# Squares of an RMS norm summed in pairs by GpSimd before the column sum

**Trace summary.** How to read it: one execution, slowest core, us unless ns; L and a number is a source line. 1 busy time by engine, 2 the same in 40 slices (tenths; PEclk the granted TensorE clock), 3 DMA queues, 4 the chain that set the end, 5 groups by cost and what they waited for, 6 DMA issues and landing times.

```text
span 1639.0 us, 22821 instructions; the slowest of 8 cores (1636.5 to 1639.0 us)
## 1 busy us (share of the span) xinstructions
PE 1583.4 (97%) x7520; PEld 733.2 (45%) x7672; DVE 1068.5 (65%) x1705; ACT 605.9 (37%) x1079; POOL 84.0 (5%) x110
## 2 busy tenths in 40 slices
PE   5999999999999999999899999999999999999996
PEld 1444444444444444444454545444444444444442
DVE  3776657877779987674534333316777777777767
ACT  3211133322222222455566666673332222222243
POOL 0000000121200000000000000010000000000000
PEclk9999999999999999999999999999999999999998
DMA  9521314221313131102100000050321313132105
GB/s 210 129 39 20 58 39 64 38 73 25 53 22 58 35 52 24 26 1 42 36 11 1 11 2 1 1 91 1 65 40 26 52 26 49 30 44 34 27 1 206
DMA packets 28802, 72.18 MB, mean 44 GB/s; under 512 B 1744, under 2 KB 3024, under 8 KB 27664
## 3 DMA queue, kind: packets, MB, share of 16 engines
q0 software_dynamic: 24960, 47.78, 18.7%
q1 hardware_dynamic: 3728, 22.94, 4.2%
HBM read 108.27 MB, written 8.39 MB: 71 GB/s over the span
## 4 chain that ended last, share of the span: by engine, by line
PE 94%; DVE 2%; ACT 1%; DMA 1%; issue 1%; SPq 0%; DVEq 0%; ACTq 0%
PE ps L301 76%; PE ps L994 4%; PE ps L967 3%; PE ps L996 3%; PE ps L966 3%; PE ps L328 2%; PE ps L452 1%; PE ps L920 1%; DMA sb_h<-xT 1%; DMA sb_E<-sb_W 0%; DVE sb_h L348 0%; ACT sb_E L988 0%; ACT sb_sq L319 0%; DVE sb_A L348 0%; ACT sb_sq L1002 0%
## 5 line engine op out<-in xcount | busy, mean ns | idle before, releaser
L301 PE MATMUL ps<-sb_A,sb_W 128*128 128x512 bf16 x3752 | 847.4, 379 | 4.2
L301 PEld LDWEIGHTS ps<-sb_A,sb_W 128*128 128x128 bf16 x3832 | 374.9, 98 | 451.9
L301 PE MATMUL ps<-sb_B,sb_W 128*128 128x512 bf16 x1634 | 384.8, 379 | 1.6
L365 DVE TENSOR_TENSOR sb_h<-ps,sb_h 128x512 f32<-128x512 f32 x384 | 259.8, 687 | 66.8 <-PE ps L301 64.3
L600 DVE SCALAR_TENSOR_TENSOR sb_E<-sb_Dg,sb_cst,sb_E 128x512 f32<-128x512 f32 x352 | 265.1, 753 | 38.2 <-DVE sb_E L600 1.8
L301 PEld LDWEIGHTS ps<-sb_B,sb_W 128*128 128x128 bf16 x1664 | 162.8, 98 | 196.3 <-issue 0.2
L605 ACT ACTIVATE sb_E<-sb_E,sb_cst 128x512 f32<-128x512 f32 x176 | 127.2, 723 | 333.6 <-DVE sb_E L600 333.4
L590 ACT COPY sb_Dg<-ps 128x512 f32<-128x512 f32 x176 | 103.0, 585 | 253.8 <-PE ps L301 247.8
L596 DVE TENSOR_SCALAR sb_E<-sb_Dg,sb_cst 128x512 f32<-128x512 f32 x176 | 87.2, 495 | 139.3 <-ACT sb_Dg L590 138.8
L892 DVE CAST sb_B<-ps 128x512 bf16<-128x512 f32 x90 | 62.2, 691 | 126.7 <-PE ps L301 74.7
L319 ACT ACTIVATE sb_sq<-sb_h 128x1024 bf16<-128x1024 f32 x80 | 83.9, 1054 | 129.5 <-DVE sb_h L365 100.0
(11 more groups left out here) (79 smaller groups left out, 793.4 us busy)
## 6 DMA issues: line engine op xcount, KB each, us to landing
sb_W<-w_up POOLq DMA_DIRECT2D x44, 512.0 KB, 5.4
sb_W<-w_down POOLq DMA_DIRECT2D x10, 1024.0 KB, 11.2
sb_W<-w_in POOLq DMA_DIRECT2D x8, 768.0 KB, 8.8
sb_h<-xT SPq DMA_DIRECT2D x3, 2048.0 KB, 12.3
outT<-sb_h SPq DMA_DIRECT2D x3, 2048.0 KB, 7.3
sb_h<-xT SPq DMA_DIRECT2D x4, 512.0 KB, 8.4
sb_W<-w_out POOLq DMA_DIRECT2D x1, 2048.0 KB, 16.6
sb_W<-w_o POOLq DMA_DIRECT2D x8, 256.0 KB, 10.5
```

What stands on the lines that cost most here:

```text
L301: ins = e.matmul(banks[bank][:, :], l, r, start=(i == 0), stop=(i == n - 1))
L365: add("dve", lambda e: e.tensor_tensor(out=hv.ap, in0=banks[bank][:, :], in1=hv.ap, op=ALU.add), r=[PS[bank], hv], w=[hv])
```

**Starting point.**

- time, median of 3 runs: 1641.02 us (1640.37 to 1691.46)
- profiled execution: 1640.71 us, span of its slowest core 1639.0 us
- TensorE matmul busy: 1583.4 us, 97% of the span, 7520 instructions
- VectorE busy: 1068.5 us, 65%
- ScalarE busy: 605.9 us, 37%
- GpSimd busy: 84.0 us, 5%, 110 instructions
- chain of waits that ended last: PE 94%, DVE 2%, ACT 1%, DMA 1%, issue 1%
- column sums of norms, L328: 177 recorded
- squares of h, L319: 80 passes of 128x1024, mean 1054 ns
- residual additions, L365: 384, mean 687 ns
- scalings into A, L348: 96, mean 745 ns

**Computes.**

```python
def rms_norm(x, g):
    xf = x.astype(jnp.float32)
    y = xf * lax.rsqrt(jnp.mean(xf * xf, axis=-1, keepdims=True) + EPS)
    return (y * g.astype(jnp.float32)).astype(x.dtype)

for layer in range(DEPTH):
    hn = rms_norm(h, attn_norm[layer])
    h = h + (short_conv_mixer(hn, ...) if layer < N_A else mla_attention(hn, ...))
    h = h + conv_ffn(rms_norm(h, ffn_norm[layer]), ...)
    if layer == N_A - 1:
        kv = shared_kv(h, ...)          # begins with a norm of h
return rms_norm(h, final_norm)
```

**Modification.** On chosen tiles ScalarE writes the squares of two chunks in float32 to the buffer E (`sq2`), GpSimd adds the two halves into one bfloat16 chunk, and TensorE does one column sum for the pair. The sums come later: one in the tile, after group 6, and three in the next tile, after groups 0, 1 and 3; the Ln and Exp follow group 3 in place of group 1, and the eight scalings stand at groups 4 to 7 in place of 2 to 7. Paired are the first three tiles of each `proj_stage` and of `ffn1_tail`, and the first two of `ffn0_tail`. POOLP orders two GpSimd memsets against the additions.

```diff
@@ -262,6 +262,7 @@
         HAL = [Res("HAL%d" % j) for j in range(8)]
         CST = Res("CST")
         CB = Res("CB")
+        POOLP = Res("POOLP")
         EPSC = Res("EPSC")
         OUT = [Res("OUT%d" % i) for i in range(16)]
 
@@ -310,6 +311,7 @@
                 self.n, self.src, self.gcol, self.dst, self.nfeat, self.rs = chunks, src, gcol, dst, nfeat, rs
                 self.bank = None
                 self.pending = []
+                self.paired = False
 
             def sq(self, c, n):
                 s_ = sqi[0] % 2
@@ -317,17 +319,29 @@
                 v = sq.at(s_ * 2 * K, n * TT)
                 s = self.src(c, n)
                 add("act", lambda e: e.activation(out=v.ap, in_=s.ap, func=AF.Square), r=[s], w=[v])
-                self.pending.append((c, n, v))
+                self.pending.append((c, n, v, c + n == self.n))
 
             def mm(self):
                 if self.bank is None:
                     self.bank = self.pool.next()
                 bank = self.bank
-                c, n, v = self.pending.pop(0)
+                c, n, v, last = self.pending.pop(0)
                 for i in range(n):
                     add("pe", lambda e, i=i: e.matmul(banks[bank][:, :], ones, v.ap[:, i * TT:(i + 1) * TT],
-                                                      start=(c + i == 0), stop=(c + i == self.n - 1)),
+                                                      start=(c + i == 0), stop=(last and i == n - 1)),
                         r=[v, CB], w=[PS[bank]])
+
+            def sq2(self, c):
+
+                s_ = sqi[0] % 2
+                sqi[0] += 1
+                f = E.at(s_ * 4 * K, 2 * TT, F32)
+                v = sq.at(s_ * 2 * K, TT)
+                s = self.src(c, 2)
+                add("act", lambda e: e.activation(out=f.ap, in_=s.ap, func=AF.Square), r=[s], w=[f])
+                add("pool", lambda e: e.tensor_tensor(out=v.ap, in0=f.ap[:, 0:TT], in1=f.ap[:, TT:2 * TT],
+                                                      op=ALU.add), r=[f, POOLP], w=[v])
+                self.pending.append((c, 1, v, c + 1 == self.n - 1))
 
             def sqmm(self, c, n):
                 self.sq(c, n)
@@ -368,18 +382,27 @@
         def closing(norm, n):
 
             out = [[] for _ in range(n)]
+            paired = norm.paired
 
             def f0():
                 norm.mm()
-                norm.sq(6, 2)
+                norm.sq2(6) if paired else norm.sq(6, 2)
 
             def f1():
+                norm.mm()
+                if not paired:
+                    norm.fin()
+
+            def f2():
                 norm.mm()
                 norm.fin()
             out[0].append(f0)
             out[1].append(f1)
+            if paired:
+                out[3].append(f2)
+            first = 4 if paired else 2
             for c in range(8):
-                out[2 + c * (n - 2) // 8].append(lambda c=c: norm.scale(c))
+                out[first + c * (n - first) // 8].append(lambda c=c: norm.scale(c))
             return out
 
         def merged(*lists):
@@ -399,6 +422,12 @@
                 mm_group(bank, pairs, rr)
                 resid(bank, oc, tt)
                 play(fill, oc)
+                if norm.paired:
+                    if oc == 6:
+                        norm.mm()
+                    if oc in (3, 5, 7):
+                        norm.sq2(oc - 3)
+                    continue
                 if oc in sums:
                     norm.mm()
                 if oc in (3, 5, 7):
@@ -778,9 +807,10 @@
                     add("act", lambda e, t=t: e.activation(out=t.ap, in_=t.ap, func=AF.Sin, bias=ccol(C_BIAS),
                                                            scale=ccol(C_SIGN)), r=[t, CST], w=[t])
             wdma(wuk, wuk_d[:, :], "wa0")
-            add("pool", lambda e: e.memset(kr0.ap[64:128, :], 0.0), w=[kr0])
+            add("pool", lambda e: e.memset(kr0.ap[64:128, :], 0.0), w=[kr0, POOLP])
             sines()
             norms = [hnorm(tt, None, As) for tt in range(NTT)]
+            norms[0].paired = norms[1].paired = True
             kvw = wdkv.ap.rearrange("p (k n) -> p k n", k=8)
             qw = wdq.ap.rearrange("p (k n) -> p k n", k=8)
             krw = wkr.ap.rearrange("p (k n) -> p k n", k=8)
@@ -853,7 +883,7 @@
                         r=[tj], w=[cj], dma="ct%d%d" % (i, j))
                 add("sp", lambda e, tj=tj: e.dma_start(out=tj.ap[lo, :], in_=tj.ap[hi, :]), r=[tj], w=[tj],
                     dma="st%d" % j)
-            add("pool", lambda e: e.memset(kr1.ap[lo, :], 0.0), w=[kr1])
+            add("pool", lambda e: e.memset(kr1.ap[lo, :], 0.0), w=[kr1, POOLP])
 
             def kr_copy():
                 add("sp", lambda e: e.dma_start(out=kr1.ap[hi, :], in_=kr0.ap[lo, :]), r=[kr0], w=[kr1], dma="kr1")
@@ -1062,6 +1092,8 @@
 
         def ffn1_tail(groups):
             norms = [hnorm(tt, C_FINAL, H) for tt in range(NTT)]
+            for tt in range(NTT - 1):
+                norms[tt].paired = True
 
             def store(tt):
                 add("sp", lambda e: e.dma_start(out=out_d[tt], in_=H(0, tt, 8).ap), r=[H(0, tt, 8)], w=[OUT[tt]],
```

**Predicted.** The prediction took TensorE to bound the kernel (97% busy). Its terms, 9.5 us saved less 4.7, 4.1 and 0.9 us of delays, summed to -0.2 us: no change, 1641 us, range 1634 to 1648.

**After the run.** About level: a run takes 0.21% more time than it did.

The time became 1643.95 us (median of 13 runs, lowest 1643.33) against 1640.77 us for the kernel before, measured beside it: ratio 1.0021, 95% interval 1.0012 to 1.0029. That is 3.4 us (0.0021 x 1640.77) slower, a small loss that is clear of the noise, where no change was forecast. The medians of all runs also hold executions in which the cores of one die were given a lower clock; the ratios leave those out.

What follows compares the result with a forecast made beforehand.

Steps and rivals of the forecast that it cites:

- the sum after group 6: Paired tiles: behind the GpSimd add (1.7 us); fits in projections, misses by 0.5 us in three FFN tiles; 4.1 us with table loads.
- the saving: Eleven paired tiles, four column sums saved on each: 44 x 0.216 = 9.5 us less in TensorE's stream.
- the wait for the first Square in the four unpaired last tiles: Last tile of each stage: TensorE waits 0.95 us in two projections, 1.4 us in two FFN ends, 4.7 us together.
- the end: At the very end: scalings bunched into the last four groups put VectorE's last residual add about 0.9 us later.
- the closing sums wait for nothing: Closing sums in the next tile: the forecast's sum held no term for their waiting on late VectorE work.
- the sentence on a slower end: Add takes twice the estimate, slows VectorE, closing sums wait, eleven tiles lose 1.3 us each: 1655 us; slower had chance 0.02.

**Why the prediction missed.**

The forecast was a sum of terms that left the time as it was, 0.2 us less; it became 3.4 us longer. The mechanism was right for most terms. The step that failed is the one that let GpSimd's addition delay only the sum after group 6 and kept VectorE at its old speed: the sums of the closing then also waited. That stood at nothing in the sum and cost 2.3 us, the largest part of the gap. The forecast waits were each a little short besides.

**The main cause.** The change takes 44 column sums of 0.216 us, 9.5 us, out of TensorE's stream, and puts waits worth more into it. Two things make them. First, the later closing: with it alone, no work on GpSimd and no sum saved, the kernel was 5.4 us slower (ratio 1.0033). Ln and Exp now stand in ScalarE's program in front of a Square that TensorE wants soon after. Second, the way through GpSimd at the two FFN ends. Against the kernel with the late closing alone, the change should be shorter there by 20 sums, 4.3 us, and is longer by 2.5 us: a cost of 6.9 us. TensorE's six waits for GpSimd's additions account for it (6.1 us recorded, 7.1 us of delay). 5.4 + 6.9 - 9.5 = 2.8, and 0.7 us in the attention stage, make 3.5 us, against 3.4 measured.

**Right: the saving.** The forecast had 0.216 us for each of 44 sums. In a projection, where GpSimd's additions hide, issuing each tile's first Square ahead of Ln and Exp brought 2.59 us, exactly 12 sums.

**Right: the wait for the first Square in the four unpaired last tiles.** Forecast 0.95 us in a projection and 1.4 us at an FFN's end, 4.7 us in all; recorded 0.93, 0.92, 1.36 and 1.36, 4.6 us. With the Square put ahead of Ln and Exp these waits were gone.

**Right, partly by luck: the sum after group 6 in three paired FFN tiles.** The forecast gave it a wait of 0.5 us, and a table load of 1.28 us more in two of the tiles: 4.1 us. Recorded were 1.57 and 1.79 us in the two with the load and 0.91 us in the third, 4.3 us. The luck is in the way from the end of the Square to the sum, put at 1.7 us for the addition alone. It was 1.72, 1.94 and 2.28 us: an addition of 1.32, 1.43 and 1.77 us, more than the 1.28 us that it took alone, and 0.4 to 0.5 us in which one engine's result reached the next, which the forecast left out.

**Right: the end.** 0.9 us later was forecast for the bunched scalings; from TensorE's last weight load outside the column sums to the last scaling the changed kernel lost 0.8 us.

**Wrong: the closing sums wait for nothing.** The sum of terms counted the addition only as a delay in front of the sum after group 6, with VectorE at its old speed. That VectorE slows beside it and that the closing sums then wait was left to the sentence on a slower end, and priced at 1655 us. It did happen, in a small size: recorded 0.63, 0.59 and 0.58 us, 1.8 us, a delay of 2.3 us. The slowing shows in VectorE: from the first scaling to the last residual addition of a tile it took 7.72 us in the changed kernel, 5.87 us with the same closing and no GpSimd. Adding 44 GpSimd additions that nobody reads to the kernel before moved the same kind of wait from 0.21 to 2.04 us, so the slowing alone can make one. In the changed kernel two links lead to the 0.6 us: VectorE's 1.85 us, and the addition's own 1.27 us between Square and sum. Each is more than 0.6 us; what share is whose was not run by itself. With the tile's first Square put ahead of Ln and Exp, VectorE was only 0.83 us later, and the closing sum behind it waited 1.52 us: there the slowing is not the whole reason.

**Too small: each wait, by 0.16 us.** A recorded wait delays TensorE by more than its length. With the late closing alone, a projection has one wait of 0.93 us more and is 1.09 us longer; the end of the first FFN has one of 1.36 us and is 1.52 us longer. The likely reason is in the records: a wait is counted from the end of the matmul before it, whose record is 0.38 us long, where the next matmul in a dense stream starts after 0.216 us. In delays, the ten waits are 5.2 us (forecast 4.7), 4.7 us (4.1) and 2.3 us (0). With the end and attention, 5.2 + 4.7 + 2.3 + 0.8 + 0.7 - 9.5 = 4.2 us; about 0.5 us comes back at the FFN ends, where small stops of the kernel before are gone. That leaves 3.7 us, against 3.4 measured.

**Why the FFN ends lost and the projections gained.** With only the projections paired the kernel was faster than before, ratio 0.9974 (0.9964 to 0.9985), and there no sum waited for GpSimd. The reason is argued from distances in the traces. The late closing gives VectorE two scalings and one residual addition in each of a tile's last four groups. With the late closing alone these take 1.93 us, from the start of one pair of scalings to the start of the next. A group of TensorE has eight matmuls in a projection, 1.73 us, and six at an FFN's end, 1.30 us. So VectorE falls behind by 0.2 us a group in the one and by 0.63 us in the other, before GpSimd slows it.

**What to carry to other kernels.**

Moving work off the busiest engine pays only where the new path is hidden in program order: look at what the helper engine's queue holds in front of the result. Putting one Square of each tile ahead of Ln and Exp turned a loss of 0.2% into a gain of 0.3%. An addition on GpSimd was not free for VectorE: count it against VectorE's slack in that stage, not against GpSimd's idle time. Read VectorE's need from the starts of its instructions: here one addition and two scalings took 1.93 us a group, where their durations add up to 2.2 us.

**What the runs showed of the hardware.**

GpSimd and VectorE disturb each other by where VectorE's inputs lie. The scaling, with two inputs in SBUF, went from 0.745 to as much as 1.76 us beside an addition on GpSimd, and the addition from 1.27 to 1.77 us; the residual addition, with one input in PSUM, stayed at 674 to 693 ns. The Trainium skill, "SBUF — State Buffer", section "Who interferes with whom", says that a VectorE instruction with two SBUF inputs contends with a GpSimd instruction that reads SBUF, and one with at most one SBUF input does not, outside the two-port modes. Both halves agree with these rows.

With the 44 unread additions in the kernel before, TensorE's clock fell after a wait of 2.04 us at the end of the second FFN. Two stretches of that run (us, busy time and count of each engine, granted clock, DMA share, GB/s):

```profile
1604.00:1607.00 3.00, 0.96 (x6) 0.30 (x4) 3.00 (x5) 1.06 (x1) 0.33 (x2) 1.00 0.00 0
1607.00:1610.80 3.80, 3.80 (x11) 1.36 (x11) 0.81 (x2) 2.26 (x3) 1.69 (x2) 0.55 1.03 418
```

The granted clock went from 1.00 to 0.55, near the 1.2 GHz level, for the 3.8 us after the wait, and the matmuls came 0.43 us apart, not 0.216. This nearly doubled the price of that one wait. At the end of the first FFN the same run has a wait of 2.05 us on every core; behind it the matmuls of four cores slowed in this way (the stage 4.3 us longer) and those of the other four did not (2.6 us). In the changed kernel, matmuls came at the full rate after its wait of 1.79 us.

The attention stage was 0.73 us longer with the change, 0.64 us with the Square ahead of Ln and Exp, 0.29 us with the projections alone paired and 0.30 us with the unread additions, which keep every column sum; with the late closing alone it was not longer. It comes in single steps of at most 0.3 us, each at one matmul. Nothing in that stage differs in the program; the cause stays open and was not tried.
